# Griffin-style block on eight cores: scores in their own PSUM bank, two reorderings on VectorE, a wait and a store moved

## Chip, cores and metric

One Trainium2 chip, all 8 NeuronCores, one program. The metric is the device time in microseconds of the slowest core, as the median of several executions. Beside it there is one profiled execution, with the instructions of every core.

## What is computed

```python
hn = rmsnorm(h, norm_mix)
proj = hn @ w_in          # GLA q|k|v|g|alpha_lowrank, SWA q|k|v, gate_a, gate_b
y_gla = gla_branch(...) @ w_branch_gla
y_swa = swa_branch(...) @ w_branch_swa
merged = sigmoid(gate_a) * y_gla + sigmoid(gate_b) * y_swa
h = h + merged @ w_out
h = h + square(relu(rmsnorm(h) @ w_up)) @ w_down
```

with, in the gated linear attention (4 heads, keys 128 wide, values 256 wide, chunks of 64 tokens),

```python
cum = cumsum(log_alpha within a chunk)
q_dec, k_dec = q * exp(cum), k * exp(-cum)
k_to_end = k * exp(total - cum)
o = tril(q_dec @ k_dec.T) @ v + q_dec @ state     # state: decayed sum of k_to_end.T @ v of earlier chunks
```

The sequence has 1024 tokens, the model is 1024 wide, the MLP 4096. All is float32.

## The kernel before

Each core computes 128 of the 1024 tokens, and from the tokens before them, given in reverse order, only what it needs: the decayed keys and the state. The cores don't talk to each other.

**Products.** A float32 operand is split into a high half, rounded to fp32r, and a low half, the rest. `three` (L964 to L968) makes each product of three matmuls: high by high, high by low, low by high. Each gives 512 columns to a PSUM bank, or fewer.

**Weights.** They come as pieces of 128 x 1024 (512 KB), numbered m = 0 to 147 in the order of use. SP loads a piece to a raw slot (`w_raw`, later `w_gt` and `w_more` too), ScalarE copies its high half to one of 5 slots of `w_hi` (L470), VectorE subtracts it from the piece into `w_lo` (L693), TensorE uses both. A copy into `w_hi` waits until TensorE is done with the piece 5 before; a load waits until the subtraction of the piece that held its slot is done.

**Order.** `STEPS` is a list written by hand, and all of TensorE, ScalarE and VectorE go through it in the same order. At each step ScalarE and VectorE first make the high and low halves that `hi_ahead` and `lo_ahead` place there: a return of 4 (`AHEAD`) lets the low halves run up to 4 pieces ahead of those the step ends with, a smaller one fewer. Then comes the engine's own work for the step. Each engine works strictly in its order; semaphores tie them together. The steps that matter here:

- K, KA, Z, EX h, KT h: keys of head h, their decay, the exponentials (ScalarE `decays`, L530 to L534), the products with the keys (VectorE `weigh`, L777 to L780), and then TensorE's transposes (L1100), which ScalarE and VectorE split into `kend` high (L598) and low (L838). The low product waits in `kend_lo`; G 0 needs all four.
- SQ, SKV, GQ, GB, GA, GG, V: projections of the core's own tokens, in PSUM banks 0 and 1 by turns. "SQ, 1, 0, 2" is the half 1 of the columns, pieces 0 and 1 of 4.
- SC: the scores of the linear attention, 4 matmuls (L1123). VectorE copies them under the causal mask to `masked` (L857). SWAT: transposes of q and k of the window attention to banks 4 to 6 (L1108, L1111).
- G i: the history's sum, banks 2 and 3. V i: values of the own tokens, and with the same pieces the states, to banks 2 and 3, from which ScalarE copies them (L631, `state0_done`). S i: scores of the window attention, in banks 6 and 7 for even i, 4 and 5 for odd.
- BG i, MT i, O i, HT i, U i: the branch's product, whose eviction (`gate_a` L918, `merged` L921) gives the merged rows; their transposes (L1242), split into `act_m` high (L657) and low (L924); the product with `w_out`, evicted as `h` (L931); its transposes (L1248), split into `act_h` (L662, L936); the MLP's first product.
- D: the second product of the MLP, into banks 6 and 7. After the last, VectorE adds `h1` in three parts (L957), and ScalarE stores each (L683).

```python
def low(m):
    size, s = piece_size(m), m % SLOTS
    dve.wait_ge(hi_done, m + 1)
    v.tensor_tensor(w_lo[:, s, 0:size], raw_piece(w_at(m), size),
                    w_hi[:, s, 0:size].bitcast(F32), ALU.subtract).then_inc(lo_done, 1)
```

Of the kernel before, what the change touches and what calls it, by code (L numbers as in the profile page):

```python
# [23 lines left out]
ALU = mybir.AluOpType  # L24
# [4 lines left out]
P = 128  # L29
# [156 lines left out]
def lo_ahead(step):  # L186

    whole = len(step) == 2 or step[3] == 4
    if step == ("O", 0, 0, 1):
        return AHEAD - 2  # L190
    return AHEAD - 2 if whole and step[0] in ("BG", "O", "U") else AHEAD


def program(nc, xt, xh, x_own, consts, wt, wga, wa2, params, out):
    with ExitStack() as ctx:
# [3 lines left out]
        def sem(name):  # L199
            return ctx.enter_context(nc.semaphore(name))  # L200
# [133 lines left out]
        k_left, kt_pe, kend_hi, kend_lo = sem("k_left"), sem("kt_pe"), sem("kend_hi"), sem("kend_lo")  # L334
# [79 lines left out]
        def _(sp):  # L414
# [34 lines left out]

            sp.wait_ge(stored, len(OUT_PARTS) * 16)  # L450
# [11 lines left out]
        def _(act):  # L462
# [91 lines left out]
            for step in STEPS:  # L554
# [41 lines left out]
                elif name == "KT":  # L596
                    act.wait_ge(kt_pe, i + 1)
                    a.activation(kend[:, i, 0],  # L598
# [82 lines left out]
            for n, cc in enumerate(OUT_PARTS):  # L681
                act.wait_ge(out_done, n + 1)
                act.dma_start(out[:, cc], out_tok[:, cc]).then_inc(stored, 16)  # L683
# [3 lines left out]
        def _(dve):  # L687
# [84 lines left out]
            def weigh(h):  # L772

                k = k_raw(h)
                dve.wait_ge(k_out, h + 1)
                dve.wait_ge(decayed, 5 * h + 1)
                v.tensor_tensor(t_e[:, h % 2, P:], t_e[:, h % 2, P:], k[:, P:], ALU.mult)  # L777
                dve.wait_ge(decayed, 5 * h + 5)
                v.tensor_tensor(k_dec[:, h], k_dec[:, h], k[:, 0:P], ALU.mult)
                v.tensor_tensor(k_end0[:, h], k_end0[:, h], k[:, 0:CHUNK], ALU.mult).then_inc(k_left, 1)  # L780
# [25 lines left out]
            for step in STEPS:  # L806
# [46 lines left out]
                elif name == "SC":  # L853
                    dve.wait_ge(sc_pe, 1)
                    dve.wait_ge(const_set, 3)
                    for h in range(GLA_HEADS):
                        v.copy_predicated(masked[:, h], causal, blocks(5)[:, h]).then_inc(masked_done, 1)  # L857
# [103 lines left out]
        def _(pe):  # L961
# [84 lines left out]
            for step in STEPS:  # L1046
# [55 lines left out]
                elif name == "SWAT":  # L1102

                    pe.wait_ge(qk_norm, 3)
                    pe.wait_ge(masked_done, GLA_HEADS)
# [13 lines left out]
                elif name == "SC":  # L1119
                    pe.wait_ge(q_done, 1)  # L1120
                    pe.wait_ge(k_left, GLA_HEADS)
                    for h in range(GLA_HEADS):
                        ins = t_.matmul(blocks(5)[:, h], k_dec[:, h], q_dec[:, h], start=True, stop=True)  # L1123
# [17 lines left out]
                elif name == "V":  # L1141

                    if i == 1:
                        pe.wait_ge(state0_done, 2)

                    def states(m, q):
                        if i == 0:
                            pe.wait_ge(g_lo, KB)
                        for e in range(2):
                            h = slice((2 * i + e) * DK, (2 * i + e + 1) * DK)  # L1150
                            for f in range(2):
                                k = 2 * q + f
                                c = slice(f * HALF + e * DV, f * HALF + (e + 1) * DV)
                                ins = three(ps[:, 2 + e, 0:DV], (gt[0][:, k, h], gt[1][:, k, h]),
                                            (w_hi[:, m % SLOTS, c], w_lo[:, m % SLOTS, c]), k == 0, k == KB - 1)
                        return ins
# [12 lines left out]
                elif name == "S":  # L1169

                    if i == 0:
                        pe.wait_ge(kend_lo, GLA_HEADS)
                        pe.wait_ge(swat_lo, 2)
                    elif i == 1:
                        pe.wait_ge(ke_done, 1)
                        pe.wait_ge(masked_done, GLA_HEADS)
                    else:
                        pe.wait_ge(s_left, i - 1)
# [184 lines left out]
```

## Time and profile before

| | us |
|---|---|
| median of 3 executions | 358.2 (357.93 to 358.4) |
| the profiled execution | 357.23 |
| its span, first to last instruction, slowest core (3) | 355.4 |
| spans of cores 0 to 7 | 353.2, 352.7, 351.4, 355.4, 354.6, 354.6, 353.1, 351.4 |
| busy: TensorE, VectorE, ScalarE | 340.1, 278.5, 246.7 |
| mean granted TensorE clock of the cores | 0.986 to 0.995 |

The page is of core 3, the slowest, and so is each row below unless it says otherwise. Times in rows count from the first instruction of the span. The execution takes 1.8 us more than the span. A row of a timeline gives the start, the duration, the engine and line, what it writes and reads, how many are merged, and in brackets how long the engine stood idle before and what ended that.

### The profile page before, as it was taken

Reading aid. Unit: us, or ns where it says so; the run is one execution under the profiler, and the core shown is the slowest. Engines: PE = TensorE matmul, PEld = TensorE weight load, DVE = VectorE, ACT = ScalarE, POOL = GpSimd, SP = SyncE. Lnnn points to the kernel's source line nnn. Section 1 sums busy time; section 2 is a strip of 40 time slices with the busy share of each in tenths; the row PEclk is TensorE's granted clock in tenths of the full one; section 3 lists DMA queues with packets and bytes.
Section 4 is the critical chain, followed back from the end, with each engine's and each line's share of the span. In section 5 each row is a group of like instructions: output and inputs, shape, how many; then the busy total and the mean of one; then the engine's idle time right before and its main releaser. Section 6 shows DMA issues by size and latency. Waiting matters only on the chain.

```text
span 355.4 us, 4400 instructions; the slowest of 8 cores (351.4 to 355.4 us)
## 1 busy us (share of the span) xinstructions
PE 340.1 (96%) x1612; PEld 272.9 (77%) x1612; DVE 278.5 (78%) x333; ACT 246.7 (69%) x332; POOL 1.0 (0%) x7
## 2 busy tenths in 40 slices
PE   7399999999899989999999999999999999999996
PEld 6288778888688878878887587687778888888884
DVE  2499489895978646437778984989899998988893
ACT  3696478865877445533749797886789887888880
POOL 0000000000000000000000000000000000000000
PEclk9699999999999999999999999999999999999999
DMA  8988334332567752553427999999999999999961
GB/s 204 280 256 271 121 90 149 118 107 64 157 234 210 246 184 101 184 229 120 142 98 240 298 336 344 346 326 321 318 342 334 337 311 333 332 350 335 312 224 59
DMA packets 23637, 83.21 MB, mean 234 GB/s; under 512 B 2752, under 2 KB 3136, under 8 KB 23616
## 3 DMA queue, kind: packets, MB, share of 16 engines
q1 hardware_dynamic: 22608, 81.34, 70.4%
q10 hardware_dynamic: 1008, 1.59, 1.5%
q8 instruction: 13, 0.21, 0.2%
q14 instruction: 8, 0.07, 0.1%
HBM read 82.40 MB, written 0.52 MB: 233 GB/s over the span
## 4 chain that ended last, share of the span: by engine, by line
PE 85%; DVE 8%; DMA 3%; issue 1%; ACT 1%; SPq 0%; DVEq 0%
PE ps L966 26%; PE ps L968 25%; PE ps L967 25%; DVE w_lo L693 4%; DMA w_raw<-wt 3%; PE ps L1235 1%; PE ps L1225 1%; PE ps L1258 1%; PE ps L996 1%; PE ps L995 1%; PE ps L1100 1%; PE ps L1206 1%; PE ps L1203 1%; PE ps L1057 1%; DVE t_e L766 1%
## 5 line engine op out<-in xcount | busy, mean ns | idle before, releaser
L693 DVE TENSOR_TENSOR w_lo<-w_raw,w_hi 128x1024 fp32r<-128x1024 f32 (+1 forms) x79 | 92.6, 1205 | 13.2 <-ACT w_hi L470 13.0
L470 ACT ACTIVATE w_hi<-w_raw 128x1024 fp32r<-128x1024 f32 (+1 forms) x79 | 80.4, 1043 | 23.6 <-PE ps L968 20.8
L693 DVE TENSOR_TENSOR w_lo<-w_gt,w_hi 128x1024 fp32r<-128x1024 f32 x34 | 40.1, 1218 | 2.2 <-ACT w_hi L470 2.2
L470 ACT ACTIVATE w_hi<-w_more 128x1024 fp32r<-128x1024 f32 x35 | 36.8, 1060 | 7.3 <-PE ps L968 7.3
L470 ACT ACTIVATE w_hi<-w_gt 128x1024 fp32r<-128x1024 f32 x34 | 35.8, 1060 | 7.6 <-PE ps L968 7.4
L693 DVE TENSOR_TENSOR w_lo<-w_more,w_hi 128x1024 fp32r<-128x1024 f32 x35 | 40.7, 1218 | 0.0
L966 PE MATMUL ps<-w_hi,xo_hi 128*128 128x512 f32 x96 | 38.8, 404 | 0.4 <-ACT state L631 0.4
L968 PE MATMUL ps<-w_hi,xo_lo 128*128 128x512 f32 x96 | 37.6, 391 | 0.0
L967 PE MATMUL ps<-w_lo,xo_hi 128*128 128x512 f32 x96 | 37.6, 391 | 0.0
L966 PE MATMUL ps<-xg_hi,w_hi 128*128 128x512 f32 x64 | 26.5, 414 | 2.9 <-DVE w_lo L693 2.9
L966 PE MATMUL ps<-w_hi,act_h_hi 128*128 128x512 f32 x64 | 26.0, 406 | 0.2 <-DVE act_h_lo L936 0.2
L968 PE MATMUL ps<-xg_hi,w_lo 128*128 128x512 f32 x64 | 25.8, 403 | 0.0
L967 PE MATMUL ps<-xg_lo,w_hi 128*128 128x512 f32 x64 | 25.8, 402 | 0.0
L966 PE MATMUL ps<-w_hi,act_u_hi 128*128 128x512 f32 x64 | 25.3, 395 | 0.0
L968 PE MATMUL ps<-w_hi,act_h_lo 128*128 128x512 f32 x64 | 25.1, 392 | 0.0
L968 PE MATMUL ps<-w_hi,act_u_lo 128*128 128x512 f32 x64 | 25.1, 392 | 0.0
L967 PE MATMUL ps<-w_lo,act_h_hi 128*128 128x512 f32 x64 | 25.0, 390 | 0.0
L967 PE MATMUL ps<-w_lo,act_u_hi 128*128 128x512 f32 x64 | 24.9, 389 | 0.0
L966 PE MATMUL ps<-kend,w_hi 128*128 128x512 f32 x56 | 22.3, 399 | 0.0
L967 PE MATMUL ps<-kend,w_hi 128*128 128x512 f32 x56 | 22.1, 394 | 0.0
L968 PE MATMUL ps<-kend,w_lo 128*128 128x512 f32 x56 | 22.1, 394 | 0.0
L966 PEld LDWEIGHTS ps<-w_hi,xo_hi 128*128 128x128 f32 x96 | 18.0, 188 | 5.2 <-issue 0.7
(210 smaller groups left out, 648.4 us busy)
## 6 DMA issues: line engine op xcount, KB each, us to landing
w_raw<-wt SPq DMA_DIRECT2D x71, 512.0 KB, 5.1
w_more<-wt SPq DMA_DIRECT2D x35, 512.0 KB, 18.8
w_gt<-wt SPq DMA_DIRECT2D x34, 512.0 KB, 18.0
w_raw<-xt SPq DMA_DIRECT2D x8, 512.0 KB, 10.0
w_raw<-xh SPq DMA_DIRECT2D x8, 448.0 KB, 4.5
x_res<-x_own ACTq DMA_DIRECT2D x1, 512.0 KB, 9.0
wa_raw<-wa ACTq DMA_DIRECT2D x1, 256.0 KB, 4.4
const<-consts ACTq DMA_DIRECT2D x1, 256.0 KB, 6.9
```

What stands on the lines that cost most here:

```text
L470: a.activation(w_hi[:, m % SLOTS, 0:size], raw_piece(n, size), ACT.Copy).then_inc(hi_done, 1)
L693: v.tensor_tensor(w_lo[:, s, 0:size], raw_piece(w_at(m), size), w_hi[:, s, 0:size].bitcast(F32), ALU.subtract).then_inc(lo_done, 1)
L766: v.tensor_tensor_scan(e[:, P + 1:], t_b[:, P:SEQ - 1], t_a[:, P:SEQ - 1], 0.0, ALU.add, ALU.subtract).then_inc(scanned, 1)
L966: t_.matmul(o, x[0], w[0], start=start, stop=False)
L967: t_.matmul(o, x[0], w[1], start=False, stop=False)
L968: return t_.matmul(o, x[1], w[0], start=False, stop=stop)
L995: t_.matmul(ps[:, g, :], cut, xg[0][:, k, c], start=k == 0, stop=False)
L996: ins = t_.matmul(ps[:, g, :], cut, xg[1][:, k, c], start=False, stop=k == KB - 1)
L1057: ins = t_.matmul(ps[:, 4 + g, :], w_a2[:, i * DK:(i + 1) * DK], a_low[:, g * HALF:(g + 1) * HALF], start=True, stop=True)
L1100: ins = t_.transpose(blocks(6 + j // 4)[:, j % 4], t_e[:, i % 2, (j + 1) * P:(j + 2) * P], ident)
L1203: t_.matmul(o, masked[:, h], v_tok[:, h], start=True, stop=False, skip_group_check=True)
L1206: ins = t_.matmul(o[r], q_dec[:, h, r], state[:, c, h], start=False, stop=True, skip_group_check=True)
```

## The change

It has six parts. (1) In `STEPS` the step EX 3 stands ahead of SQ 0, 2, 4. (2) `lo_ahead` returns 3 in place of 4 for five steps, so a low half of a weight piece is made one step later at each. (3) `k_left` is now signalled after the product of the history's keys; a new semaphore `k_small` is signalled after the two small products that follow. The transposes wait for `k_left` alone, SC and ScalarE's `kend` copy for `k_small`. (4) The scores of SC go to bank 7 in place of 5. SWAT no longer waits for the masks; S 0 does, in place of S 1. (5) V 1 waits for the copied states ahead of its first state product, not ahead of its first product. (6) The last third of the output is stored by SP, not by ScalarE.

```diff
--- before.py
+++ after.py
@@ -68,7 +68,7 @@
 
 STEPS = [("K", 0), ("K", 1), ("Z", 0), ("SKV", 0, 0, 2), ("EX", 0), ("Z", 1), ("SKV", 0, 2, 4), ("KT", 0), ("EX", 1),
          ("KA", 2), ("Z", 2), ("K", 2), ("KT", 1), ("SQ", 0, 0, 2), ("EX", 2), ("KA", 3), ("Z", 3), ("K", 3), ("KT", 2),
-         ("SQ", 0, 2, 4), ("EX", 3), ("SQ", 1, 0, 2), ("KT", 3), ("SQ", 1, 2, 4), ("QN", 0),
+         ("EX", 3), ("SQ", 0, 2, 4), ("SQ", 1, 0, 2), ("KT", 3), ("SQ", 1, 2, 4), ("QN", 0),
          ("G", 0), ("GQ", 0, 0, 2), ("G", 1), ("GQ", 0, 2, 4), ("G", 2), ("GB", 0, 0, 2), ("QT", 0), ("G", 3),
          ("GB", 0, 2, 4), ("SC", 0), ("SWAT", 0), ("G", 4), ("GB", 1, 0, 2), ("KE", 0), ("G", 5), ("GB", 1, 2, 4),
          ("G", 6), ("G", 7),
@@ -188,6 +188,8 @@
     whole = len(step) == 2 or step[3] == 4
     if step == ("O", 0, 0, 1):
         return AHEAD - 2
+    if step in (("BG", 1, 0, 2), ("MT", 0), ("MT", 1), ("O", 1, 1, 2), ("HT", 0)):
+        return AHEAD - 1
     return AHEAD - 2 if whole and step[0] in ("BG", "O", "U") else AHEAD
 
 
@@ -331,7 +333,8 @@
 
         z_pe, z_abs, z_ln, z_min = sem("z_pe"), sem("z_abs"), sem("z_ln"), sem("z_min")
         scanned, decayed = sem("scanned"), sem("decayed")
-        k_left, kt_pe, kend_hi, kend_lo = sem("k_left"), sem("kt_pe"), sem("kend_hi"), sem("kend_lo")
+        k_left, k_small, kt_pe, kend_hi, kend_lo = (sem("k_left"), sem("k_small"), sem("kt_pe"), sem("kend_hi"),
+                                                    sem("kend_lo"))
         g_hi, g_lo = sem("g_hi"), sem("g_lo")
 
         qt_pe, q_done, sc_pe, masked_done, ke_pe, ke_done = (sem("qt_pe"), sem("q_done"), sem("sc_pe"),
@@ -447,6 +450,8 @@
                 size = PIECE if kind == "x" else piece_size(i)
                 sp.dma_start(raw_piece(n, size), src).then_inc(raw_in[raw_slot(n)], 16)
 
+            sp.wait_ge(out_done, len(OUT_PARTS))
+            sp.dma_start(out[:, OUT_PARTS[-1]], out_tok[:, OUT_PARTS[-1]]).then_inc(stored, 16)
             sp.wait_ge(stored, len(OUT_PARTS) * 16)
 
 
@@ -595,6 +600,7 @@
                     a.activation(dst, b, ACT.Copy, scale=rs_col[:, 0:1]).then_inc(left[OUT[step[0:2]] % 2], 1)
                 elif name == "KT":
                     act.wait_ge(kt_pe, i + 1)
+                    act.wait_ge(k_small, i + 1)
                     a.activation(kend[:, i, 0],
                                  pair(6)[:, 0:HIST].rearrange("p (t c) -> p t c", c=P), ACT.Copy).then_inc(kend_hi, 1)
                 elif name == "SWAT":
@@ -678,7 +684,7 @@
                     if i >= 2:
                         act.wait_ge(piece_done, end_of(("D", i - 2, 0, 4)))
                     a.activation(act_u[0][:, i % 2], blocks(2 + i % 2), ACT.Copy).then_inc(u_hi, 1)
-            for n, cc in enumerate(OUT_PARTS):
+            for n, cc in enumerate(OUT_PARTS[:-1]):
                 act.wait_ge(out_done, n + 1)
                 act.dma_start(out[:, cc], out_tok[:, cc]).then_inc(stored, 16)
 
@@ -774,10 +780,10 @@
                 k = k_raw(h)
                 dve.wait_ge(k_out, h + 1)
                 dve.wait_ge(decayed, 5 * h + 1)
-                v.tensor_tensor(t_e[:, h % 2, P:], t_e[:, h % 2, P:], k[:, P:], ALU.mult)
+                v.tensor_tensor(t_e[:, h % 2, P:], t_e[:, h % 2, P:], k[:, P:], ALU.mult).then_inc(k_left, 1)
                 dve.wait_ge(decayed, 5 * h + 5)
                 v.tensor_tensor(k_dec[:, h], k_dec[:, h], k[:, 0:P], ALU.mult)
-                v.tensor_tensor(k_end0[:, h], k_end0[:, h], k[:, 0:CHUNK], ALU.mult).then_inc(k_left, 1)
+                v.tensor_tensor(k_end0[:, h], k_end0[:, h], k[:, 0:CHUNK], ALU.mult).then_inc(k_small, 1)
 
             def dense_wait(step):
                 dve.wait_ge(piece_done, end_of(step))
@@ -854,7 +860,7 @@
                     dve.wait_ge(sc_pe, 1)
                     dve.wait_ge(const_set, 3)
                     for h in range(GLA_HEADS):
-                        v.copy_predicated(masked[:, h], causal, blocks(5)[:, h]).then_inc(masked_done, 1)
+                        v.copy_predicated(masked[:, h], causal, blocks(7)[:, h]).then_inc(masked_done, 1)
                 elif name == "G":
                     dve.wait_ge(g_hi, i + 1)
                     v.scalar_tensor_tensor(gt[1][:, i], ps[:, 2 + i % 2, :], cols[:, C_MIX + i:C_MIX + i + 1],
@@ -1102,7 +1108,6 @@
                 elif name == "SWAT":
 
                     pe.wait_ge(qk_norm, 3)
-                    pe.wait_ge(masked_done, GLA_HEADS)
                     pe.wait_ge(kend_lo, GLA_HEADS)
                     for b in range(KB):
                         t_.transpose(blocks(4 + b // 4)[:, b % 4], q_tok[:, b * P:(b + 1) * P], ident)
@@ -1118,9 +1123,9 @@
                     ins.then_inc(qt_pe, 1)
                 elif name == "SC":
                     pe.wait_ge(q_done, 1)
-                    pe.wait_ge(k_left, GLA_HEADS)
+                    pe.wait_ge(k_small, GLA_HEADS)
                     for h in range(GLA_HEADS):
-                        ins = t_.matmul(blocks(5)[:, h], k_dec[:, h], q_dec[:, h], start=True, stop=True)
+                        ins = t_.matmul(blocks(7)[:, h], k_dec[:, h], q_dec[:, h], start=True, stop=True)
                     ins.then_inc(sc_pe, 1)
                 elif name == "KE":
                     pe.wait_ge(swat_lo, 2)
@@ -1140,10 +1145,9 @@
                     ins.then_inc(piece_done, 1)
                 elif name == "V":
 
-                    if i == 1:
-                        pe.wait_ge(state0_done, 2)
-
                     def states(m, q):
+                        if i == 1 and q == 0:
+                            pe.wait_ge(state0_done, 2)
                         if i == 0:
                             pe.wait_ge(g_lo, KB)
                         for e in range(2):
@@ -1171,9 +1175,9 @@
                     if i == 0:
                         pe.wait_ge(kend_lo, GLA_HEADS)
                         pe.wait_ge(swat_lo, 2)
+                        pe.wait_ge(masked_done, GLA_HEADS)
                     elif i == 1:
                         pe.wait_ge(ke_done, 1)
-                        pe.wait_ge(masked_done, GLA_HEADS)
                     else:
                         pe.wait_ge(s_left, i - 1)
                     for e in range(2):
```

On VectorE, at the last head's decay (t_e, k_dec and k_end are the products with the keys, kend the low half of the transposed keys), before:

```order
L838 TENSOR_TENSOR kend<-ps,kend 128x896
L693 TENSOR_TENSOR w_lo<-w_raw,w_hi 128x1024 x2
L777 TENSOR_TENSOR t_e<-t_e,k_raw 128x896
L779 TENSOR_TENSOR k_dec<-k_dec,k_raw 128x128
L780 TENSOR_TENSOR k_end<-k_end,k_raw 128x64
L693 TENSOR_TENSOR w_lo<-w_raw,w_hi 128x896
L693 TENSOR_TENSOR w_lo<-w_raw,w_hi 128x1024
L838 TENSOR_TENSOR kend<-ps,kend 128x896
```

and after the change:

```order
L844 TENSOR_TENSOR kend<-ps,kend 128x896
L783 TENSOR_TENSOR t_e<-t_e,k_raw 128x896
L785 TENSOR_TENSOR k_dec<-k_dec,k_raw 128x128
L786 TENSOR_TENSOR k_end<-k_end,k_raw 128x64
L699 TENSOR_TENSOR w_lo<-w_raw,w_hi 128x1024 x2
L699 TENSOR_TENSOR w_lo<-w_raw,w_hi 128x896
L699 TENSOR_TENSOR w_lo<-w_raw,w_hi 128x1024
L844 TENSOR_TENSOR kend<-ps,kend 128x896
```

The three products with the keys have moved ahead of two weight subtractions. On ScalarE the five exponentials of EX 3 have moved ahead of one copy to w_hi and the eviction of SQ 0 in the same way.

On VectorE, from the first merged half to the first half of h, before:

```order
L921 TENSOR_TENSOR merged<-merged,gate_a 128x512
L693 TENSOR_TENSOR w_lo<-w_more,w_hi 128x1024 x4
L924 SCALAR_TENSOR_TENSOR act_m_lo<-ps,act_m_hi 128x512
L918 SCALAR_TENSOR_TENSOR gate_a<-gate_a,ps 128x512
L921 TENSOR_TENSOR merged<-merged,gate_a 128x512
L693 TENSOR_TENSOR w_lo<-w_more,w_hi 128x1024 x2
L693 TENSOR_TENSOR w_lo<-w_gt,w_hi 128x1024
L924 SCALAR_TENSOR_TENSOR act_m_lo<-ps,act_m_hi 128x512
L693 TENSOR_TENSOR w_lo<-w_gt,w_hi 128x1024 x2
L931 TENSOR_TENSOR h<-ps,x_res 128x512
```

and after the change:

```order
L927 TENSOR_TENSOR merged<-merged,gate_a 128x512
L699 TENSOR_TENSOR w_lo<-w_more,w_hi 128x1024 x3
L930 SCALAR_TENSOR_TENSOR act_m_lo<-ps,act_m_hi 128x512
L699 TENSOR_TENSOR w_lo<-w_more,w_hi 128x1024
L924 SCALAR_TENSOR_TENSOR gate_a<-gate_a,ps 128x512
L927 TENSOR_TENSOR merged<-merged,gate_a 128x512
L699 TENSOR_TENSOR w_lo<-w_more,w_hi 128x1024 x2
L930 SCALAR_TENSOR_TENSOR act_m_lo<-ps,act_m_hi 128x512
L699 TENSOR_TENSOR w_lo<-w_gt,w_hi 128x1024 x3
L937 TENSOR_TENSOR h<-ps,x_res 128x512
```

Each act_m_lo has moved ahead of one weight subtraction; the same happens to the first half's four act_h_lo behind these rows.

## Rows read from the trace of the kernel before

**Rows 1.** The page, busy us of each engine, share of the span and instructions

```profile
PE 340.1 (96%) x1612; PEld 272.9 (77%) x1612; DVE 278.5 (78%) x333; ACT 246.7 (69%) x332; POOL 1.0 (0%) x7
```

**Rows 2.** Waits of TensorE, 90 to 270 us: us in total, times, longest

```profile
PE ps L966 <- DVE act_m_lo L924: 1.3, 2, 0.8
PE ps L1100 <- DVE k_end L780: 1.2, 1, 1.2
PE ps L1108 <- issue: 1.2, 1, 1.2
PE ps L966 <- ACT state L631: 0.4, 1, 0.4
PE ps L966 <- DVE act_h_lo L936: 0.2, 1, 0.2
```

**Rows 3.** Timeline of VectorE, 90.5 to 98 us

```profile
91.19 2.35 DVE L693 TENSOR_TENSOR w_lo<-w_raw,w_hi 128x1024 fp32r<-128x1024 f32 x2
93.46 1.08 DVE L777 TENSOR_TENSOR t_e<-t_e,k_raw 128x896 f32<-128x896 f32 x1
...
96.94 1.08 DVE L838 TENSOR_TENSOR kend<-ps,kend 128x896 fp32r<-128x896 f32 x1
```

**Rows 4.** Timeline of TensorE, 94.5 to 99 us

```profile
94.93 0.98 PE L1100 MATMUL ps<-const,t_e 128*128 128x128 f32 x7 [1.23 <-DVE k_end L780]
95.67 0.48 PE L966 MATMUL ps<-w_hi,xo_hi 128*128 128x512 f32 x1
...
98.51 0.39 PE L966 MATMUL ps<-kend,w_hi 128*128 128x512 f32 x1
```

**Rows 5.** Timelines of VectorE and TensorE around the masks, 130 to 132 us

```profile
130.79 0.89 DVE L857 COPY_PREDICATED masked<-const,ps 128x128 f32<-128x128 int32 x4
...
131.78 1.06 PE L1108 MATMUL ps<-const,q_tok 128*128 128x128 f32 x8 [1.19 <-issue]
```

**Rows 6.** Timeline of TensorE, the first product of V 1

```profile
173.51 0.50 PE L966 MATMUL ps<-w_hi,xo_hi 128*128 128x512 f32 x1 [0.41 <-ACT state L631]
```

**Rows 7.** Timeline of VectorE, 240.5 to 260 us

```profile
241.38 4.62 DVE L693 TENSOR_TENSOR w_lo<-w_more,w_hi 128x1024 fp32r<-128x1024 f32 x4
...
246.52 0.68 DVE L918 SCALAR_TENSOR_TENSOR gate_a<-gate_a,ps 128x512 f32<-128x512 f32 x1
247.23 0.69 DVE L921 TENSOR_TENSOR merged<-merged,gate_a 128x512 f32<-128x512 f32 x1
...
251.24 0.68 DVE L924 SCALAR_TENSOR_TENSOR act_m_lo<-ps,act_m_hi 128x512 fp32r<-128x512 f32 x1
...
255.11 0.69 DVE L931 TENSOR_TENSOR h<-ps,x_res 128x512 f32<-128x512 f32 x1 [0.92 <-PE ps L968]
```

**Rows 8.** Timelines of ScalarE and TensorE in the same stretch

```profile
243.81 0.58 ACT L657 ACTIVATE act_m_hi<-ps 128x512 fp32r<-128x512 f32 x1
...
246.75 0.47 PE L966 MATMUL ps<-w_hi,act_m_hi 128*128 128x512 f32 x1 [0.79 <-DVE act_m_lo L924]
...
252.07 0.47 PE L966 MATMUL ps<-w_hi,act_m_hi 128*128 128x512 f32 x1 [0.50 <-DVE act_m_lo L924]
```

**Rows 9.** Timelines of VectorE and ScalarE at the end

```profile
352.33 0.76 DVE L957 TENSOR_TENSOR out_tok<-ps,h 128x256 f32<-128x256 f32 x2 [2.06 <-PE ps L968]
...
352.78 0.83 ACTq L683 DMA_DIRECT2D out<-out_tok  x2
```

**Rows 10.** Last two loads, stretch 248.4 to 344.3, last piece's use, core 6's wait

```profile
L448 SPq DMA_DIRECT2D w_more<-wt x2: 1045/1201/1357, 325.2 to 326.6; - x2
...
DMA to landing us min/median/max: 17.7/17.7/17.8
...
248.40:344.30 95.90, 95.18 (x436) 77.54 (x435) 90.02 (x95) 79.66 (x97) 0.00 (x0) 1.00 0.99 328
...
348.69 0.39 PE L966 MATMUL ps<-w_hi,act_u_hi 128*128 128x512 f32 x1
...
ACT w_hi L470 <- DMA w_more<-wt: 1.6, 4, 0.7
```

The first two lines are of SP's issues (durations in ns, first and last start; then from issue to landing), the third is of a view by stretches: the stretch, its length, busy us of TensorE, its weight loads, VectorE, ScalarE and GpSimd with their instructions, the granted TensorE clock, the DMA engines' busy share, GB/s. The fourth is a product with the last piece of weights, the fifth a wait of core 6 between 310 and 350 us.

## The prediction

> **What bounds the kernel now.** The page comes first: TensorE is busy 96% of the span [rows 1], so only the 4% in which it stands still can be won, and the question is who makes it wait. Its list of waits between 90 and 270 us answers that [rows 2]: one wait each of 1.2 us for the decayed key rows (L1100) and of 1.2 us ahead of the query transposes (L1108), 1.3 us in two waits for the merged rows' low halves, 0.4 us for the copied states, 0.2 us for the low halves of h1. Third, the timelines around each wait tell what comes next if it goes. Fourth, the weight stream, since less waiting makes weights be wanted earlier.
>
> An idle time understates how late a product is: a 512-column product's row is 0.39 us long, yet with nothing to wait for the next starts 0.237 us after it (12 of them from 95.67 to 98.51 [rows 4]). So 0.16 us is added: L1100 is 1.39 us late, L1108 1.35, the merged ones 0.95 and 0.66, h1's 0.38, 4.73 in all.
>
> **Step A, EX 3 moved up.** The last head's key product (L777) ran at 93.46, behind two weight subtractions of 2.35 us together, from 91.19 [rows 3]. Now it goes first and ends at 91.19 + 1.08 = 92.27. TensorE is free at 94.93 - 1.39 = 93.54, so its transposes do not wait and start 1.39 earlier. What is late next: G 0 needs the last head's low half, the subtraction at 96.94, done at 98.02 [rows 3], and G 0 started at 98.51 [rows 4]. VectorE has the same instructions ahead of that subtraction in either order, and its rows have no idle there; it ends at 98.02 again. TensorE reaches G 0 at 98.51 - 1.39 = 97.12 and stands until 98.02 + 0.06 (the distance that L1100 kept from its releaser, 94.87 to 94.93). **A gives 0.43**, bounds 0 and 1.39. The exponentials go ahead of one w_hi copy and one eviction on ScalarE, but its last kend copy too has unchanged work ahead of it. The two subtractions pushed back by 1.3 us delay SP's next two loads as much; no wait of TensorE for weights stands in its list [rows 2], so I cost that at nothing; if that cover were gone it would be up to 1.3. Signalling k_left one product earlier costs nothing and gives nothing: the other three transposes are not in the list. ScalarE's new wait for k_small is for 0.34 us of work that ends long before the transposes it already waits for.
>
> **Step B, scores in bank 7.** The transposes at 131.78 follow the last of four masked copies, over at 130.79 + 0.89 = 131.68, by 0.10 [rows 5]. They wrote bank 5, which those copies read. With the scores in bank 7 the wait goes, and TensorE runs on from the scores. The masks are next needed at S 0, five G and GB steps later, where masked_done now stands; VectorE masks while TensorE transposes. **B gives 1.35**, bounds 0 (if it is not this wait) and 1.35; a wait taken away costs nothing here, nor in C.
>
> **Step C, the wait for the states.** V 1 started at 173.51, 0.41 idle behind ScalarE's state copies [rows 6]; its first six products write another bank. With the wait behind those six (6 x 0.237 = 1.4 us), the copies are over by then. **C gives 0.45**, between the idle, 0.41, and 0.57 with the 0.16.
>
> **Step D, merged rows' low halves.** Four weight subtractions stood ahead of act_m_lo from 241.38 to 246.00 [rows 7], one every 1.135 us, though its input was there at 243.81 + 0.58 = 244.39 [rows 8]. With three ahead it runs from 244.78 to 245.46, and TensorE, free at 246.75 - 0.95 = 245.80, does not wait. But the fourth now stands ahead of gate_a, which runs at 246.52 as before, and merged ends at 247.92 as before [rows 7]. MT 1 transposes that: TensorE has done its one O piece by 247.2 and must wait until about 248.0. So 0.95 shrinks to about 0.2 there. The second act_m_lo (251.24 [rows 7]) now goes ahead of one subtraction, at 250.11, done by 250.8; TensorE needs it at 252.07 - 0.66 - 0.21 = 251.20 and does not wait. From here **0.87** is won. VectorE gains as much: it had 0.92 idle ahead of h [rows 7], which starts when TensorE is through. Past it VectorE has no idle until the second HT, so although TensorE reaches U 0 1.25 us early (the 0.38 goes too), it waits for the second half's act_h_lo and keeps 0.87. **D gives 0.87**, bounds 1.99 (0.95 + 0.66 + 0.38) and nothing; a loss would need a subtraction moved back to come too late, and the fourth, done at 246.60, is used after MT 1, past 248.
>
> **Step E, the last store from SP.** ScalarE issued the last two stores in 0.83 us from 352.78, so the third at about 353.2; its data were ready at 353.09 [rows 9]. SP issues at 353.1. **E gives 0.1**; bounds: 0.42, half of the 0.83, and a loss of 1.2, the time of an SP issue with its queue full [rows 10]; the queue is empty by then, so I take the small gain.
>
> **Sum.** 0.43 + 1.35 + 0.45 + 0.87 + 0.1 = 3.2 us. From the profiled execution's 357.23 us that makes 354.03; the median of the runs, 358.2, stands 0.97 above it, so the forecast is **355.0 us**.
>
> **A rule weighed: the stream of weights.** From 248.4 to 344.3 us the DMA engines are 99% busy at 328 GB/s [rows 10]; 61 pieces of 524,288 bytes land in 95.9 us, 1.57 us each, while TensorE uses one in 12 x 0.237 / 2 = 1.42 us. So the stream falls behind. The last piece is issued at 326.6, lands 17.7 us later at 344.3, is ready 1.05 + 1.22 us after that at 346.6, and is used at 348.69 [rows 10]: 2.1 us in hand. A, B and C lie ahead of the saturated stretch, whose loads wait for TensorE's progress, and shift it with them; D lies behind its start and uses up 0.87 of the 2.1. The Trainium skill's HBM Reference (Specifications) gives a core about 358 GB/s of its pair's memory. By that a piece takes 1.46 us, still longer than TensorE's 1.42, so the page too says that the stream sets the end at last, later than the trace does; with its figure the sum would keep all of D.
>
> **Rivals.**
> *The stream takes D back.* Core 6 already has ScalarE waiting 1.6 us for w_more [rows 10]. If the slowest core is one with nothing in hand, D is lost: 358.2 - 2.3 = 355.9. Against: the profiled slowest core has 2.1 us.
> *The bank is not what L1108 waits for.* The list calls its releaser "issue" [rows 2]. Then B gives nothing: 356.4. Against: the 0.10 us behind the masks [rows 5]; masked_done is one of its three waits.
> *More than forecast.* If VectorE reached the G 0 subtraction sooner, A would be 1.39 whole: 354.0. Against: no idle to draw on.
> *Slower.* All loads of the saturated stretch start 2.2 us sooner but the stream slows: to end 0.7 us later than before, the last piece must be used at 349.4, so land at 347.1 where 344.3 - 2.2 = 342.1 is due: 5.0 us over 95.9, a rate under 328 x 95.9 / 100.9 = 312 GB/s. It decides from there; the price then is 358.9. Against: nothing in the change adds bytes or packets.
> The change not doing what it says is excluded for the order, which the listed rows show; for B it is the second rival.
>
> **Chances and range.** Forecast 0.75; stream takes D 0.12; more 0.04; B nothing 0.05; slower 0.02; the remaining 0.02 for several small losses that leave the time as it was. About 0.2% (0.7 us) is what a measurement of this kernel can tell from no change. Faster by more than that: 0.96; within: 0.02; slower: 0.02. The range runs from A whole, 354.0, widened by 0.1, to B nothing, 356.4: 353.9 to 356.4.
>
> **What would show it.** L1108 within 0.15 us of the scores; no idle ahead of the last L1100 but about 0.95 ahead of G 0; V 1 without idle, and none at its first state product; no wait for act_m_lo, but some 0.75 ahead of the second four merged transposes and 0.5 ahead of the U pieces that need the second half of act_h_lo. It is wrong if TensorE waits for w_lo in the last 20 us, or if G 0 does not wait.

## The result and the profile after

The change is faster: 355.9 us median (355.48 to 356.23, 5 executions) against 358.4 (357.93 to 359.72, 5) on the same chip. The ratio is 0.9932, with an interval of 0.9906 to 0.9957: 2.4 us won, 1.5 to 3.4. The forecast was 355.0: 0.9 too low, with the measured time inside its range of 353.9 to 356.4. The profiled execution of the change took 355.9 us. Its span is 354.1 us (cores 0 to 7: 351.9, 354.1, 350.7, 354.1, 349.7, 353.0, 352.8, 351.2). Executions disturbed by a slower clock are left out everywhere; where too few others remain, their times stand here in place of an interval. Comparisons are with the kernel before on the same chip, whose median was 358.4 on the first and 355.9 to 356.7 on others.

The page of the change, core 3, busy time of each engine:

```profile
PE 342.0 (97%) x1612; PEld 274.1 (77%) x1612; DVE 279.0 (79%) x333; ACT 246.2 (70%) x332; POOL 1.0 (0%) x7
```

Waits of TensorE from 90 to 270 us (total, times, longest), to be held against [rows 2]:

```profile
PE ps L972 <- DVE kend L844: 0.9, 1, 0.9
PE ps L1246 <- DVE merged L927: 0.6, 1, 0.6
PE ps L972 <- DVE act_h_lo L942: 0.4, 1, 0.4
```

4.3 us of idle have become 1.9. Waits for the query transposes, for the states and for act_m_lo are gone. The three that remain are those forecast as "late next". The same view from 300 us on has a line that was empty on this core before:

```profile
PE ps L972 <- DVE w_lo L699: 2.0, 4, 1.2
```

This is the line that the prediction named as its failure. In TensorE's timeline the four waits are:

```profile
334.48 0.50 PE L972 MATMUL ps<-w_hi,act_u_hi 128*128 128x512 f32 x1 [1.16 <-DVE w_lo L699]
...
343.93 0.47 PE L972 MATMUL ps<-w_hi,act_u_hi 128*128 128x512 f32 x1 [0.47 <-DVE w_lo L699]
...
346.12 0.51 PE L972 MATMUL ps<-w_hi,act_u_hi 128*128 128x512 f32 x1 [0.16 <-DVE w_lo L699]
...
347.25 0.50 PE L972 MATMUL ps<-w_hi,act_u_hi 128*128 128x512 f32 x1 [0.17 <-DVE w_lo L699]
```

The view of the slots `w_more` says who was late: ScalarE's last copy waits for DMA, not for TensorE as before. The rows are SP's loads, ScalarE's copies and VectorE's subtractions (durations in ns, first and last start), and then what their idle time ended with.

```profile
L451 SPq DMA_DIRECT2D w_more<-wt x35: 327/1117/4156, 200.0 to 325.1; - x35
L475 ACT ACTIVATE w_hi<-w_more x35: 1041/1062/1071, 218.3 to 344.2; 128x1024 fp32r<-128x1024 f32 x35
...
  PE ps L974: 4.5, 15
  DMA w_more<-wt: 3.2, 8
...
DMA to landing us min/median/max: 8.8/19.1/21.7
```

The last load is issued at 325.1, 1.5 us earlier than before [rows 10], but takes 19.1 us to land in place of 17.7. It lands at 344.2, where it was 344.3: the stream's end has not moved. ScalarE copies the piece at once, at 344.2, where the same view of before had 345.5, since it still waited for TensorE there. TensorE had moved far more by then: on this core the first product of U that needs the second half of act_h_lo starts at 261.3, where it was 266.0. (2.0 us of these 4.8 lie ahead of G 0. Step A has 0.35 of them; the rest is a start that differs between cores and executions.)

The stretch of [rows 10] in the change, same columns:

```profile
248.40:344.30 95.90, 93.83 (x429) 76.33 (x428) 87.75 (x92) 77.33 (x95) 0.00 (x0) 1.00 0.97 321
```

Most of the fall from 328 is that the DMA engines are less busy, 0.97 for 0.99: from 340.0 to 344.3 us their share is 0.39, where it was 0.70. From 215 to 335 us they are busy throughout:

```profile
215.00:335.00 120.00, 117.75 (x542) 94.92 (x541) 110.02 (x119) 97.00 (x118) 0.00 (x0) 1.00 1.00 328
```

328 GB/s, and 326 to 329 on the eight cores, where the kernel before has 329 to 332 in the same view. The Trainium skill's HBM Reference (Specifications) gives a core about 358 GB/s. No stretch of this length here reaches it, and the measurement decides: 326 to 332 on every core, at 100% busy.

**Three parts of the span.** Core by core, read from TensorE's timeline: the start to G 0; G 0 to the first U product that needs the second half of act_h_lo ("U 0b"); U 0b to the end. Only the middle part is alike on all cores. Means of 8 cores, us:

| | start to G 0 | G 0 to U 0b | U 0b to end | TensorE waits for weights in it | last piece landed, after U 0b |
|---|---|---|---|---|---|
| before | 96.1 | 167.51 | 89.65 | 0.04 | 79.4 |
| changed | 95.3 | 164.76 | 92.18 | 2.18 | 82.6 |

(A wait is counted as the distance between two product starts over the 0.235 us of products that don't wait.) B, C and D took 2.75 us out of the middle, the same to 0.05 on every core. The tail gave 2.5 back on average in this execution, 2.1 of it in waits for weights.

### The profile page after: what moved, and what is told of

It reads as the page before. It is cut to its first block, busy times and chain, and to the rows that moved or that the text cites. A ratio compares the mean times of both kernels' runs of the same rounds, so it can differ in the third digit from the quotient of the medians.

```text
span 354.1 us, 4402 instructions; the slowest of 8 cores (349.7 to 354.1 us)
## 1 busy us (share of the span) xinstructions
PE 342.0 (97%) x1612; PEld 274.1 (77%) x1612; DVE 279.0 (79%) x333; ACT 246.2 (70%) x332; POOL 1.0 (0%) x7
## 4 chain that ended last, share of the span: by engine, by line
PE 75%; DVE 14%; DMA 7%; issue 2%; ACT 1%; DVEq 0%; SPq 0%; ACTq 0%
PE ps L972 22%; PE ps L974 21%; PE ps L973 21%; DVE w_lo L699 9%; DMA w_raw<-wt 5%; DMA wa_raw<-wga 2%; PE ps L1001 1%; PE ps L1002 1%; PE ps L1239 1%; PE ps L1229 1%; PE ps L1262 1%; PE ps L1210 1%; PE ps L1207 1%; PE ps L1063 1%; DVE t_e L772 1%
## 5 line engine op out<-in xcount | busy, mean ns | idle before, releaser
L475 ACT ACTIVATE w_hi<-w_raw 128x1024 fp32r<-128x1024 f32 (+1 forms) x79 | 80.3, 1043 | 21.2 <-PE ps L974 17.7
L627 ACT ACTIVATE gt_hi<-ps,cols 128x512 fp32r<-128x512 f32 x8 | 5.5, 688 | 24.5 <-PE ps L974 24.5
```

The costliest lines, as they stand in the source:

```text
L475: a.activation(w_hi[:, m % SLOTS, 0:size], raw_piece(n, size), ACT.Copy).then_inc(hi_done, 1)
L627: a.activation(gt[0][:, i], ps[:, 2 + i % 2, :], ACT.Copy, scale=cols[:, C_MIX + i:C_MIX + i + 1]).then_inc(g_hi, 1)
```

## The experiments

Two theories. **Theory 1**: each step is worth what its own wait says, and the stream of weights, late by a little, takes some of it back in the last 30 us. **Theory 2**: the steps are worth what they are only together, or the missing part lies elsewhere (an earlier step, the end). First the stream is given more room, in both kernels, by opening its eight new raw slots in three stages, four of them sooner. This edit is called `lead`.

```diff
-NEW_SLOTS = {KB + FIRST[("GA", 0, 0, 2)] + 3: ("gt", RAWS_GT), ...
+NEW_SLOTS = {KB + 51: ("gt1", 2), KB + 53: ("gt2", 2), KB + 56: ("gt3", 4), ...
...
-            return w_gt[:, i, 0:size] if i < RAWS_GT else ...
+            return w_gt[:, i // 2 + i % 2 * 4, 0:size] if i < RAWS_GT else ...
...
-                if fresh == "gt":
+                if fresh == "gt1":
+                    sp.wait_ge(piece_done, FIRST[("V", 1, 0, 2)] + 1)
+                elif fresh == "gt2":
+                    sp.wait_ge(piece_done, FIRST[("V", 1, 0, 2)] + 2)
+                elif fresh == "gt3":
                     sp.wait_ge(piece_done, end_of(("V", 1, 2, 4)))
```

**1. The kernel before with lead**, label before_lead.

> The kernel before, but the eight slots in the history's place open in three stages (two after V 1's first piece, two after its second, four at its end) and hold pieces 51 to 54 and 56 to 59, so that the weight stream gets a lead of some four pieces over the 187 to 190 us at which it saturates now. Nothing else differs. Theory 1, the weight stream sets the end once TensorE waits less: before, only the cores with nothing in hand wait for it, by 0.6 us at most, so 0 to 0.6 us less than before, and all eight cores take 89.4 us from the U piece behind the second HT to the end. Theory 2, the stream is not what took the gain: within 0.3 us of before.

Ratio 0.9993 (0.9972 to 1.0014), no difference. No core waits for weights in the tail, U 0b to end 89.55 us against 89.65. The kernel before gets nothing from an earlier stream that its times can show.

**2. The changed kernel with lead**, label after_lead.

> The changed kernel with the same staged slots. Theory 1: TensorE's 3.2 us show in full, so 3.0 to 3.4 us under the kernel before with the same lead, no wait for w_lo in the last 30 us on any core, and 89.4 us from the U piece behind the second HT to the end where the changed kernel takes 92.8 on core 3. Theory 2 (the denser schedule itself slows the tail, or one of the parts D or E costs time): the tail stays above 91 us and the time within 0.5 us of the changed kernel's 355.9.

Two executions took 353.59 and 352.87 us, the kernel before 356.7 (17, 355.64 to 358.06): about 3.4 us won. In its profile the middle part is 164.78 as in the change, the tail 89.71; six cores have no wait for weights, two have 0.65 us, where theory 1 had none. On core 3 the `w_more` view reads:

```profile
L479 ACT ACTIVATE w_hi<-w_more x35: 1037/1062/1071, 218.2 to 340.6; 128x1024 fp32r<-128x1024 f32 x35
...
  PE ps L978: 6.9, 23
  DMA w_more<-wt: 0.3, 1
```

The same edit does nothing that shows before the change and removes nearly all waits for weights after it. So what is missing is in those waits. The lead that reaches the end is small: load 55 is issued 8.7 us sooner, piece 64 lands 4.4 us sooner, and the last piece lands 79.5 us behind U 0b, where it was 82.6 (means of 8 cores). In between the loads run out of slots: from 100 to 105 us behind G 0 the DMA engines are 26% busy with lead and 100% without.

**3. Step D undone** (the two lines in `lo_ahead` taken out), label after_noD.

> The changed kernel without the five earlier low halves (part D undone). Theory 1: TensorE reaches U 0 later by 0.9 to 1.3 us, but the stream sets the end, so the time is within 0.3 us of the changed kernel's. Theory 2: D's 0.87 us are real at the end, so 0.9 us above it.

Ratio 0.9951 (0.9923 to 0.9979). The middle part takes 165.72 us, 0.96 more than the change: D's price. The waits of [rows 2] for act_m_lo are back; kend's stays:

```profile
PE ps L970 <- DVE act_m_lo L928: 1.3, 2, 0.8
PE ps L970 <- DVE kend L842: 0.9, 1, 0.9
PE ps L970 <- DVE act_h_lo L940: 0.2, 1, 0.2
```

The tail has 0.7 us of waits, against 2.2 in the change's first profile and about 1 in the two that follow: some of what D wins goes in the tail. But the ratio says 1.7 us won without D, 0.7 to 0.8 less than with it. That is nearer to theory 2 (0.9 more) than to theory 1 (within 0.3), and its interval, 0.7 to 2.7 us won, excludes neither.

**4. A later stream**: the slots `w_gt` opened two pieces later, label after_late.

```diff
-NEW_SLOTS = {KB + FIRST[("GA", 0, 0, 2)] + 3: ("gt", RAWS_GT), ...
+NEW_SLOTS = {KB + FIRST[("GA", 0, 0, 2)] + 5: ("gt", RAWS_GT), ...
```

> The changed kernel with the eight slots used two pieces later in the stream's order (from piece 57, not 55), so that pieces 55 and 56 wait for a slot of w_raw. Theory 1: the stream saturates about 1 us later and the end moves by as much: 0.7 to 1.5 us above the changed kernel. Theory 2: the stream is not the limit, so within 0.3 us.

A miss for theory 1 as I had put it. Ratio 0.9901 (0.987 to 0.9931), not slower than the change. Waits in the tail were 0.36 us, and pieces 64 to 147 landed in 133.8 us, against 135.2 in the change. Either the stream ran faster by chance in that execution, or issuing later helps. Hence three repeats.

**5. and 6. The change again**, labels after_again and after_again2; **7. the later stream again**, after_late2.

> The changed kernel itself, once more. Theory 1, the weight stream sets the end: its landing time from piece 64 to piece 147 differs between executions (133.2 us as a mean of the cores before, 135.2 in the changed kernel's profile), and the time behind the second HT follows it: near 133 the tail is 90 us or less, near 135 it is 92. Time 2.5 to 3.5 us under before. Rival: the change itself slows the stream (its loads are issued 3 us sooner after the start, closer together), so 135 us and a tail of 92 in this profile again.

> The same kernel a third time, one look, on the same chip. Theory 1: another value between 133 and 136 us for pieces 64 to 147, with a tail that goes with it. Rival: 135 us and 92 us again.

> The kernel with the eight slots used two pieces later, once more. It came out with a faster stream (133.8 us from piece 64 to 147) and a tail of 90.0, against what theory 1 expected of it. If that was the order of the slots, it shows again, 133 to 134 us and 90; if it was the execution's share of the memory, it comes anywhere between 133 and 136.

after_again, on another chip: 353.83 us median (353.49 to 355.3, 8 executions), before 356.42; ratio 0.9929 (0.9904 to 0.9954), as in the first measurement. after_again2 took 354.51, after_late2 353.09. What the profiles say, means of 8 cores, us; start times are counted from G 0:

| | load 55 issued | piece 64 landed | pieces 64 to 147 | waits in the tail |
|---|---|---|---|---|
| before | 91.37 | 113.7 | 133.2 | 0.04 |
| changed | 89.57 | 112.2 | 135.2 | 2.18 |
| after_again | 89.57 | 111.7 | 134.4 | 0.94 |
| after_again2 | 89.57 | 111.9 | 134.4 | 1.25 |
| after_late | 90.34 | 111.4 | 133.8 | 0.36 |
| after_late2 | 90.34 | 111.5 | 134.1 | 0.63 |

Three things. The loads at the stream's start moved with TensorE by 1.8 us, about what B and C give together. Issued 0.8 us later (the late kernels) they land no later, so the end is not pushed back, and my expectation of run 4 failed. And the 83 pieces behind take between 134.4 and 135.2 us from one execution of the same program to the next, 0.6%, which is nearly the effect looked for.

The profiles, one execution each, can't tell 4 from 5. The spans of the cores in all executions can. Means of the 8 cores, then of the executions, us:

| | executions | mean of the spans | lowest and highest |
|---|---|---|---|
| before | 31 | 352.8 | 352.1 to 353.7 |
| before with lead (run 1) | 7 | 352.4 | 352.0 to 353.0 |
| changed (runs 5, 6) | 9 | 350.3 | 350.0 to 350.8 |
| later stream (runs 4, 7) | 4 | 349.7 | 349.6 to 349.7 |
| changed with lead (runs 2, 8) | 6 | 349.6 | 349.1 to 349.8 |
| D undone (run 3) | 4 | 351.0 | 350.2 to 351.7 |

These runs are from two chips, and the kernel before has 352.7 us on one and 352.8 on the other. What lead gives it, 0.4 us, is hardly more than its scatter. By this view the change wins 2.4 us against the kernel before on its own chip. With lead it wins 3.2, and with the later slots alone 3.1: nearly all that lead does, the opposite of what I expected. Without D it is 0.7 slower, though those four executions scatter. In both late profiles the last piece lands sooner behind U 0b, 80.4 and 80.8 us, where the changed kernel has 81.3 to 82.6. Why two pieces later are better is not shown.

**8. lead, and the last kend subtraction one piece sooner**, label after_lead_g0.

```diff
-    if step in (("BG", 1, 0, 2), ...
+    if step in (("SQ", 1, 0, 2), ("BG", 1, 0, 2), ...
```

> The changed kernel with the staged slots, and one more subtraction (piece 17) moved behind the last head's kend subtraction. From the rows: G 0 waits 1.06 us for that subtraction now, which then runs 1.14 sooner but not before ScalarE's kend copy, so G 0 starts 0.8 us sooner after the last key transposes and the time is 0.8 us under the kernel with the lead alone, 4.0 under before. Rival: the wait moves on to piece 17's low half or to ScalarE, and nothing is won.

The edit moves nothing: `lo_pieces` takes the highest limit over the steps so far, and the next step, KT 3, still allowed 4, so VectorE's order is the same as in run 2. The wait of 0.92 ahead of G 0 stayed. It is therefore a repeat of run 2: ratio 0.9915 (0.9878 to 0.9952), waits in the tail 0.08 us, its profile's slowest core 350.2.

**9. Step A's move undone**, label after_noA: EX 3 behind SQ 0, 2, 4 again, with `k_left` and `k_small` split as in the change.

> Step A alone undone (EX 3 stands behind SQ 0, 2, 4 again, everything else as changed). Theory 1 (each step is worth what its own wait says, and only the stream in the tail took something back): TensorE is 1.39 us late at the last head's transposes again (idle 1.23 ahead of them), not late at G 0 (0.9 idle now goes to under 0.15), so that G 0 starts 0.43 us later against the start of step K 3 (0.3 to 0.5). From G 0 to the second half of U 0 the time is as in the changed kernel, 164.77 us (within 0.1). Theory 2 (the steps were worth what they were only together): the wait at G 0 stays at 0.9, and A is worth the whole 1.39.

From the last of KT 2's transposes to G 0 it takes 10.54 us before and 10.19 in the change, and here 10.20 as a mean of the 8 cores. **With the semaphore split, moving EX 3 gives nothing more.** TensorE's and VectorE's timelines:

```profile
90.93 0.98 PE L1106 MATMUL ps<-const,t_e 128*128 128x128 f32 x7 [0.89 <-DVE t_e L783]
```

```profile
89.79 1.08 DVE L783 TENSOR_TENSOR t_e<-t_e,k_raw 128x896 f32<-128x896 f32 x1
90.80 0.28 DVE L785 TENSOR_TENSOR k_dec<-k_dec,k_raw 128x128 f32<-128x128 f32 x1
91.00 0.21 DVE L786 TENSOR_TENSOR k_end<-k_end,k_raw 128x64 f32<-128x64 f32 x1
91.13 2.22 DVE L699 TENSOR_TENSOR w_lo<-w_raw,w_hi 128x896 fp32r<-128x896 f32 x2
93.27 1.08 DVE L844 TENSOR_TENSOR kend<-ps,kend 128x896 fp32r<-128x896 f32 x1
```

The transposes start right after `t_e`, without `k_dec` and `k_end` (0.20 and 0.13 us to the next start), and are 1.05 us late where they were 1.39. The move takes that 1.05 too, but the kend subtraction is where it was: it starts 8.97 us behind the last of KT 2's transposes before, 8.96 in the change and 8.97 here. So G 0 waits 1.06 in the change instead. I expected 0.43 later here, and an idle of 1.23; both missed.

Nor does the split give anything once EX 3 is moved. In the change `k_end` is done at 90.94 and the transposes start at 91.90, without idle:

```profile
90.73 0.21 DVE L786 TENSOR_TENSOR k_end<-k_end,k_raw 128x64 f32<-128x64 f32 x1
```

```profile
91.90 0.93 PE L1106 MATMUL ps<-const,t_e 128*128 128x128 f32 x7
```

So by the rows either edit alone reaches the limit that the subtraction sets at G 0. That the move alone gives all of it is read from these rows; no run has the move without the split. The rest of the run is as in the change: middle part 164.75.

**10. Step B undone**, label after_noB.

```diff
                     pe.wait_ge(qk_norm, 3)
+                    pe.wait_ge(masked_done, GLA_HEADS)
...
-... blocks(7)[:, h] ...
+... blocks(5)[:, h] ...
```

(The bank is put back in both places, the scores and the masked copy.)

> Step B alone undone (scores in bank 5 again, the window attention's transposes wait for the masks). Theory 1: 1.19 us idle ahead of those transposes again (1.35 late), and G 0 to the second half of U 0 takes 164.77 + 1.35 = 166.1 us in place of 164.77 (166.0 to 166.2) on every core; nothing behind absorbs it. Theory 2 (an earlier start only moved the wait on to a later step): under 165.5 us. In the tail TensorE waits for weights about 1.3 us less than the changed kernel does at the same rate of the stream.

166.15 us in the middle part (166.12 to 166.18 on the 8 cores): B is worth 1.39. The wait returns with the others of the change unmoved, and nothing behind it absorbs it:

```profile
PE ps L1114 <- issue: 1.2, 1, 1.2
PE ps L972 <- DVE kend L844: 0.9, 1, 0.9
PE ps L1247 <- DVE merged L927: 0.6, 1, 0.6
PE ps L972 <- DVE act_h_lo L942: 0.4, 1, 0.4
```

The tail waited 0.9 us on average, about what after_again did. The rival that L1108 waits for something else is out. The 1.3 us less of the expectation did not come: the rate of the stream differs too much for that.

**11. Steps C and E undone**, label after_noCE.

```diff
+                    if i == 1:
+                        pe.wait_ge(state0_done, 2)
+
                     def states(m, q):
-                        if i == 1 and q == 0:
-                            pe.wait_ge(state0_done, 2)
...
-            sp.wait_ge(out_done, len(OUT_PARTS))
-            sp.dma_start(out[:, OUT_PARTS[-1]], out_tok[:, OUT_PARTS[-1]]).then_inc(stored, 16)
...
-            for n, cc in enumerate(OUT_PARTS[:-1]):
+            for n, cc in enumerate(OUT_PARTS):
```

> Steps C and E undone, far apart in the same run (V 1 waits for the copied states ahead of its first product again; all three stores from ScalarE). Theory 1 for C: 0.41 us idle ahead of V 1, and G 0 to the second half of U 0 takes 164.77 + 0.45 = 165.2 us (165.1 to 165.35). For E the forecast was 0.1 us, the profile of the changed kernel says nothing: from the start of the last two additions to the end of the span 3.09 us on the slowest core in both kernels. If E is worth its 0.1 this run shows 3.2 us there, with the third store's issue 0.05 us or more behind the data; if it is worth nothing 3.05 to 3.12.

165.26 us: C is worth 0.50. In the list the states are back:

```profile
PE ps L970 <- DVE act_h_lo L940: 0.4, 1, 0.4
PE ps L970 <- ACT state L635: 0.4, 1, 0.4
```

From the start of the last two additions to the end, this run takes 3.19 us on average, 3.09 to 3.31. With the store on SP it is 3.08 (2.98 to 3.15) in the change's profile and 3.19 (2.98 to 3.36) in after_again; before it was 3.24 (3.07 to 3.45), and on the profiled core 3.09 both before and after. Two profiles cannot tell if E gives its 0.1; all 14 can. The mean of the 8 cores is 3.19 to 3.24 in the three with all stores on ScalarE (mean 3.22), and 3.05 to 3.19 in the 11 with the last on SP (mean 3.13). E gives 0.09.

**12. lead, and the kend subtraction really moved**, label after_lead_kend.

```diff
-    if step in (("BG", 1, 0, 2), ...
+    if step in (("SQ", 1, 0, 2), ("KT", 3), ("BG", 1, 0, 2), ...
```

> The changed kernel with slots opened early (as in after_lead) and the last head's low half of kend (L844) ahead of one weight subtraction, which after_lead_g0 meant to do and did not, since the limit has to be lowered at the step KT 3 too. Theory 1 (the wait of 0.9 us ahead of G 0 is the subtraction's place in VectorE's order): the subtraction starts not 1.12 us earlier but when ScalarE has made the high half, about 0.9 us earlier; the wait ahead of G 0 goes to under 0.15, from the last head's transposes to G 0 it takes 3.6 to 3.7 us in place of 4.60, and the time is about 0.9 us under that of after_lead: 352.0 to 352.8 us on a chip where the kernel before takes 356.5, a ratio of 0.988. Theory 2 (the stream gives it back): the same 3.6 us, but TensorE waits 0.9 us more for weights in the last 30 us, and the ratio stays at 0.990 to 0.991.

The wait ahead of G 0 is gone. VectorE and TensorE, core 3:

```profile
87.50 3.35 DVE L703 TENSOR_TENSOR w_lo<-w_raw,w_hi 128x1024 fp32r<-128x1024 f32 x3
90.98 1.09 DVE L848 TENSOR_TENSOR kend<-ps,kend 128x896 fp32r<-128x896 f32 x1
```

```profile
92.22 0.47 PE L976 MATMUL ps<-kend,w_hi 128*128 128x512 f32 x1
```

KT 2 to G 0 takes 9.28 us, 0.91 less, as expected; ScalarE's high half, done at 90.96, is the limit now. Two executions took 351.55 and 352.59 us, where the kernel before took 355.75 to 356.22 (4): about 3.9 us. This is the fastest version in the study. The tail shows 0.4 us of waits on average (0.65 to 0.94 on four cores, none on the slowest), so theory 2 of that run holds a part: lead is nearly used up.

## Why the prediction came out as it did

| step | forecast | measured | from |
|---|---|---|---|
| A | 0.43 | 0.35 | KT 2 to G 0, before and changed; run 9 |
| B | 1.35 | 1.39 | run 10 |
| C | 0.45 | 0.50 | run 11 |
| D | 0.87 | 0.96 | run 3 |
| E | 0.1 | 0.09 | the end in all 14 profiles, run 11 |
| taken back in the tail | 0 | 0.9 to 2.2 | three profiles of the change |

**A.** The limit was right, and with it nearly the size: G 0 waits for the kend subtraction, which keeps its place, 0.90 idle where [rows 4] had none. It follows its releaser by 0.15 us, not by 0.06; that is the missing 0.09. "Signalling k_left one product earlier costs nothing and gives nothing" holds once EX 3 is moved. What I did not see is that it holds the other way round too: the signal alone gives all of A (run 9), so the reordering was not needed for it. I had judged the signal by the transposes not in the list of waits, and not by the one in it.

```profile
95.27 1.08 DVE L844 TENSOR_TENSOR kend<-ps,kend 128x896 fp32r<-128x896 f32 x1
```

```profile
96.50 0.47 PE L972 MATMUL ps<-kend,w_hi 128*128 128x512 f32 x1 [0.90 <-DVE kend L844]
```

**B.** As forecast. The transposes now start behind the scores while VectorE still masks, which [rows 5] had the other way round:

```profile
127.60 1.05 PE L1128 MATMUL ps<-q_dec,k_dec 128*128 128x128 f32 x8
128.49 0.71 PE L1113 MATMUL ps<-const,q_tok 128*128 128x128 f32 x5
```

```profile
128.87 0.89 DVE L863 COPY_PREDICATED masked<-const,ps 128x128 f32<-128x128 int32 x4
```

**C.** As forecast, no idle ahead of V 1 at 169.68, while the copies run on to 170.1.

**D.** Right to 0.1 us in its size and in what is late next: act_m_lo ahead of the fourth subtraction, then 0.64 idle for `merged` (0.79 late; 0.75 was said), and 0.4 for act_h_lo.

```profile
237.53 3.49 DVE L699 TENSOR_TENSOR w_lo<-w_more,w_hi 128x1024 fp32r<-128x1024 f32 x3
240.93 0.68 DVE L930 SCALAR_TENSOR_TENSOR act_m_lo<-ps,act_m_hi 128x512 fp32r<-128x512 f32 x1
```

```profile
244.13 0.66 PE L1246 MATMUL ps<-const,merged 128*128 128x128 f32 x4 [0.64 <-DVE merged L927]
```

**The stream is the term that was left at nothing.** The steps sum to 3.3 us (0.35 + 1.39 + 0.50 + 0.96 + 0.09; B, C and D together show 2.75, 0.1 less than one by one, so 3.2 in all), as forecast. With lead they come through: 3.2 by the spans of six executions. Without it 2.4 came through by either measure, so 0.8 is given back. The rival "the stream takes D back", given 0.12, had the mechanism and, at 355.9, the number. Its size, all of D, is near the 0.8 too, but that it is D that is lost is not shown: taking D out still cost 0.7 at the end (run 3). That 355.9 lies inside the range owes something to luck: its upper end, 356.4, was set by the rival that B gives nothing, which did not happen. Two of my sentences failed.

The first is "the profiled slowest core has 2.1 us in hand", used against that rival. For that core it is true. When a core has none in hand is told by all 14 profiles with their 112 cores: where the last piece lands less than 79.8 us behind U 0b, none of them waits in the tail; where it lands over 81, all of them do, from 0.6 us at 81 to 3.5 at 83.7. Before, core 3 had 78.2, which is 2.1 under 80.3. But the mean core had 79.4, 0.9 in hand, and core 6 80.4, none. Core 3 was the slowest because it started late (G 0 at 98.5, the mean at 96.1). That alone does not give it the most in hand: a line through the eight cores of that profile says that a core whose U 0b comes 1 us earlier gets its last piece 0.85 us earlier, so the late start explains 0.4 of the 1.2 us that core 3 has beyond the mean. The rest is not explained. With the change other cores caught up with it; the two slowest are cores 1 and 3, at 354.1 both. U 0b moved by B, C and D, 2.75 us, the stream's start by B and C, 1.8: D alone uses up the mean core's 0.9.

The second is that A, B and C "shift it with them". The stream's start they do shift, but pieces 64 to 147, a stretch at the full rate of DMA in both, took 133.2 us before and 134.4 to 135.2 in three profiles of the change. In the first of these the rate is 1% lower (above), worth 1.3 us of its 2.0. In after_again it is 330 GB/s on all cores, as before, and most of the 1.2 us more is not explained. What comes out is 82.6, 81.3 and 81.5 us for the last piece behind U 0b, and 2.2, 0.9 and 1.3 us of waits. Whether the earlier start itself slows the stream, or the one profile of before was a quick execution, stays open: there is one profile of that kernel with its own slots, and executions of one program differ by 0.6%. The nine profiles of the change and its variants without lead all lie above the 133.2 of before, at 133.8 to 135.2. The four with lead, where piece 64 lands about 4 us sooner than without, take 136.4 to 136.8, but there the DMA engines are 97 to 98% busy from 108 to 128 us behind G 0, not 100%, so they don't settle it. The start differs too: G 0 came at 92.7 to 99.3 us over cores and executions (run 12 left out), of which the change touches only the 0.35 us of A.

## What to carry to other kernels

When a wait is shortened ahead of a stretch that runs at its DMA limit, ask how early the last transfers land, and take off the forecast what they do not have in hand. Read that from every core, not from the slowest: here the slowest had 2.1 us in hand and the mean core 0.9. Undo a step that has two edits one edit at a time, since either alone may carry all of the gain. And of a limit that is a maximum over the steps so far, read the resulting order: a lowered entry may move nothing.

## What the runs showed of the hardware

- The wait for a product's low half released TensorE 0.15 us behind the end of VectorE's subtraction at G 0, but the transposes followed theirs by 0.06 and the masks by 0.10. The forecast took one distance for all.
- Eight cores that read weights at once get 326 to 332 GB/s each from 215 to 335 us, before and in the change; the same 83 pieces of 512 KB took 133.2 to 135.2 us, means of 8 cores, in ten profiles with the stream's slots opened at the same place or two pieces later.
- Loads issued 0.8 us later landed no later: piece 64 at 111.4 and 111.5 us behind G 0 (runs 4 and 7), against 111.7 to 112.2 in the three profiles of the change. Over all executions the later issue was 0.7 us faster.
